# Pooling inputs in two banks of their own, their mask and copy on GpSimd, and the keys' rotation summed after the cross queries

### What is the reference?

```python
h = x @ w_in
xp, q, k, v, xq, gates = jnp.split(h, SPLITS, axis=-1)
q = _rope_partial(q.reshape(b, s, N_Q_HEADS, HEAD_DIM), positions)
k = _rope_partial(k.reshape(b, s, N_KV_HEADS, HEAD_DIM), positions)
y_pool, new_pool = _pool_branch(xp, pool_prefix, start, pool_mix, pool_scale)
...
y_x = _cross_attention(xq.reshape(b, s, N_X_HEADS, HEAD_DIM), mem_k, mem_v)
merged = (g[:, :, 0] * (y_pool @ w_br_pool) + g[:, :, 1] * (y_swa @ w_br_swa)
          + g[:, :, 2] * (y_x @ w_br_cross))
x = _layer_norm(ALPHA * x + merged @ w_o, ln2_g, ln2_b)
```

### What was edited?

The pooling inputs are written to banks 6 and 7, which TensorE claims by their own counters, in place of banks 0 and 1. GpSimd, not VectorE, multiplies them with the mask and copies the sample's columns into `xb`. VectorE rotates and adds the keys after the cross queries, ahead of the sum of the first queries; before, it did so ahead of the pooling inputs. Two small operations on parameters move from the start of the mixing to the norm before it, ahead of the variance.

```diff
+        XP_BANK = 6
+
+        def stream_bank(n):
+            key = BLOCKS[n][0]
+            return XP_BANK + key[2] if key[0] == "xp" else n % 2
...
             def pool_sums(l):
...
+                pool.wait_ge(cache_in, (l + 1) * 80)
+                nxp = T - off_xp(l)
+                at0 = nxp - n2 - POOL_STATE
+                valid = cst[:, C_VALID + off_xp(l) + at0:C_VALID + off_xp(l) + at0 + POOL_STATE + np2]
+                for c in range(2):
+                    pool.wait_ge(xp_sum, 2 * l + c + 1)
+                    nc.gpsimd.tensor_tensor(xb[:, c, 0:POOL_STATE + np2], xp_at[c][:, at0:at0 + POOL_STATE + np2], valid, ALU.mult)
+                    nc.gpsimd.tensor_copy(xb[:, c, 2 * POOL_STATE + np2:2 * POOL_STATE + np2 + DEC_T],
+                                          xp_at[c][:, nxp - DEC_T:nxp]).then_inc(xp_in, 1)
...
-                    nc.scalar.activation(xp_at[c][:, 0:nxp], bank[AT["xp", l, c] % 2][:, nxp:2 * nxp], ACT.Copy).then_inc(half_copied, 1)
+                    nc.scalar.activation(xp_at[c][:, 0:nxp], bank[XP_BANK + c][:, nxp:2 * nxp], ACT.Copy).then_inc(half_copied, 1)
...
+                if which == 0:
+                    nc.vector.tensor_scalar(par[:, l, P_SCALE:P_SCALE + 2], par[:, l, P_SCALE:P_SCALE + 2], 0.5, None, ALU.mult)
+                    nc.vector.tensor_scalar(small[:, 32:37], par[:, l, P_SINK:P_SINK + 5], -1.0, None, ALU.mult)
                 dve.wait_ge(var_done, i + 1)
...
-                nc.vector.tensor_scalar(par[:, l, P_SCALE:P_SCALE + 2], par[:, l, P_SCALE:P_SCALE + 2], 0.5, None, ALU.mult)
-                nc.vector.tensor_scalar(small[:, 32:37], par[:, l, P_SINK:P_SINK + 5], -1.0, None, ALU.mult)
...
-                    nc.vector.scalar_tensor_tensor(out=t, in0=bank[AT[key] % 2][:, 0:n], scalar=scale, in1=t,
+                    nc.vector.scalar_tensor_tensor(out=t, in0=bank[stream_bank(AT[key])][:, 0:n], scalar=scale, in1=t,
...
-                prep_after(AT["k", l])
-                rope(0, n1, OFF1[l], [(kbuf[:, pad(l):pad(l) + n1 - DEC_T], slice(0, n1 - DEC_T)),
-                                      (kcs[:, WIN:WIN + DEC_T], slice(n1 - DEC_T, n1))])
                 prep_after(AT["v", l])
-                dve.wait_ge(cache_in, (l + 1) * 80)
                 nxp = T - off_xp(l)
-                at0 = nxp - n2 - POOL_STATE
                 for c in range(2):
                     add_half(xp_at[c][:, 0:nxp], ("xp", l, c), nxp, xp_sum)
-                    dve.drain()
-                    valid = cst[:, C_VALID + off_xp(l) + at0:C_VALID + off_xp(l) + at0 + POOL_STATE + np2]
-                    nc.vector.tensor_tensor(xb[:, c, 0:POOL_STATE + np2], xp_at[c][:, at0:at0 + POOL_STATE + np2], valid, ALU.mult)
-                    nc.vector.tensor_copy(xb[:, c, 2 * POOL_STATE + np2:2 * POOL_STATE + np2 + DEC_T],
-                                          xp_at[c][:, nxp - DEC_T:nxp]).then_inc(xp_in, 1)
+                    dve.wait_ge(xp_sum, 2 * l + c + 1)
+                    dve.sem_inc(bank_free[XP_BANK + c], 1)
                     prep_after(AT["xp", l, c])
...
+                dve.wait_ge(cache_in, (l + 1) * 80)
+                rope(0, n1, OFF1[l], [(kbuf[:, pad(l):pad(l) + n1 - DEC_T], slice(0, n1 - DEC_T)),
+                                      (kcs[:, WIN:WIN + DEC_T], slice(n1 - DEC_T, n1))])
                 add_q(0)
...
-                    b = n % 2
+                    b = stream_bank(n)
                     before = BLOCKS[n - 2][0]
-                    if before[0] == "k":
+                    if key[0] == "xp":
+                        claim(b)
+                    elif key == ("xq", l, 0):
                         pe.wait_ge(rope_raw, 5 * l + 1)
-                    elif before[0] == "v":
+                    elif key == ("xq", l, 1):
                         pe.wait_ge(v_raw, l + 1)
-                    elif before[0] == "xp":
-                        pe.wait_ge(xp_sum, 2 * l + before[2] + 1)
```

### What does the profiler show before the change?

The page is one execution under the profiler, slowest core; times in us unless marked ns, Lnnn a source line. Parts: engine busy times, 40 slices in busy tenths (PEclk is TensorE's granted clock), DMA queues, the critical chain, the costliest instruction groups (busy, mean ns, idle before and its releaser), DMA issues.

```text
span 993.9 us, 20291 instructions; the slowest of 8 cores (991.8 to 993.9 us)
## 1 busy us (share of the span) xinstructions
PE 951.0 (96%) x6702; PEld 921.0 (93%) x6702; DVE 691.2 (70%) x1062; ACT 548.3 (55%) x942; POOL 107.5 (11%) x136
## 2 busy tenths in 40 slices
PE   5999999999999999999999999999999899879996
PEld 5999999999998999989999998999998789869996
DVE  4444444446677776988777778777777887888886
ACT  5434333333456675556566556656645667657773
POOL 0000000002450000062000034000013600000000
PEclk9999999999999999999999999999999999989999
DMA  8954444443385448547776866777774998789990
GB/s 252 332 175 149 142 145 131 145 141 126 114 253 165 148 136 190 174 136 241 226 223 212 246 188 191 231 220 224 218 233 119 294 293 286 241 295 330 326 332 21
DMA packets 61909, 204.77 MB, mean 206 GB/s; under 512 B 9648, under 2 KB 11056, under 8 KB 61536
## 3 DMA queue, kind: packets, MB, share of 16 engines
q1 hardware_dynamic: 61808, 203.48, 65.9%
HBM read 201.78 MB, written 1.80 MB: 205 GB/s over the span
## 4 chain that ended last, share of the span: by engine, by line
PE 85%; DVE 5%; issue 4%; DVEq 2%; ACT 2%; DMA 1%; SPq 0%; POOL 0%; ACTq 0%; POOLq 0%
PE psum L1463 28%; PE psum L1453 13%; PE psum L1454 12%; PE psum L1455 12%; PE psum L1465 11%; PE psum L1462 2%; DVE wl L965 2%; ACT wh L616 1%; PE psum L1786 1%; DMA x<-in_x 1%; PE psum L1643 1%; DVEq L969 1%; PE psum L1771 1%; PE psum L1645 1%; PE psum L1738 1%
## 5 line engine op out<-in xcount | busy, mean ns | idle before, releaser
L965 DVE TENSOR_TENSOR wl<-raw,wh 128x1024 fp32r<-128x1024 f32 (+1 forms) x370 | 445.6, 1213 | 175.6 <-ACT wh L616 170.2
L616 ACT ACTIVATE wh<-raw 128x1024 fp32r<-128x1024 f32 (+1 forms) x370 | 378.2, 1034 | 155.9 <-PE psum L1455 95.6
L1463 PE MATMUL psum<-xs,wh 128*128 128x400 f32 (+3 forms) x1040 | 308.9, 365 | 7.6 <-DVE xs L1197 4.2
L1465 PE MATMUL psum<-xs,wl 128*128 128x200 f32 (+3 forms) x910 | 230.1, 253 | 0.0
L1463 PEld LDWEIGHTS psum<-xs,wh 128*128 128x128 f32 x1040 | 188.9, 188 | 15.9 <-issue 15.0
L1465 PEld LDWEIGHTS psum<-xs,wl 128*128 128x128 f32 x910 | 173.5, 191 | 0.1
L1453 PE MATMUL psum<-xs,wh 128*128 128x326 f32 x368 | 117.0, 318 | 10.2 <-DVE xs L1418 10.2
L1454 PE MATMUL psum<-xs,wh 128*128 128x326 f32 x368 | 116.7, 317 | 0.0
L1455 PE MATMUL psum<-xs,wl 128*128 128x326 f32 x368 | 116.1, 315 | 0.0
L1463 PE MATMUL psum<-hs,wh 128*128 128x400 f32 x352 | 104.0, 366 | 0.0
L1465 PE MATMUL psum<-hs,wl 128*128 128x200 f32 x336 | 85.3, 254 | 0.0
(11 more groups left out here) (214 smaller groups left out, 1492.7 us busy)
## 6 DMA issues: line engine op xcount, KB each, us to landing
raw<-in_w SPq DMA_DIRECT2D x346, 512.0 KB, 5.0
raw<-in_w SPq DMA_DIRECT2D x32, 384.0 KB, 4.2
cst<-in_cst SPq DMA_DIRECT2D x1, 1363.0 KB, 15.6
x<-in_x SPq DMA_DIRECT2D x4, 326.0 KB, 8.5
norm_rows<-in_rows SPq DMA_DIRECT2D x2, 576.0 KB
raw<-in_w SPq DMA_DIRECT2D x8, 128.0 KB, 7.7
mem<-in_mem SPq DMA_DIRECT2D x2, 512.0 KB, 14.1
mks<-in_mks SPq DMA_DIRECT2D x2, 256.0 KB, 3.4
```

What stands on the lines that cost most here:

```text
L616: nc.scalar.activation(wh[:, slot(b), 0:cols], landing[ROOM[b]][:, 0:cols], ACT.Copy).then_inc(w_hi, 1)
L965: nc.vector.tensor_tensor(wl[:, slot(b), part], landing[ROOM[b]][:, part], wh[:, slot(b), part].bitcast(F32), ALU.subtract).then_inc(w_lo, 1)
L1463: out = nc.tensor.matmul(both, w[0], v, start=first, stop=last)
L1465: out = nc.tensor.matmul(bank[b][:, 0:n], w[1], v[:, 0, :], start=False, stop=False)
```

### How long did it take before?

| | before |
|---|---|
| median of 3 runs | 995.57 us |
| the profiled execution | 995.47 us |
| its span, slowest core | 993.9 us |
| TensorE busy | 951.0 us (96%) |
| VectorE busy | 691.2 us (70%) |
| ScalarE busy | 548.3 us (55%) |
| GpSimd busy | 107.5 us (11%) |

### Did it help?

New time over old: 1.0047, so close to no change.

The kernel became slower. The median is 1000.87 us against 995.57 us before; the ratio is 1.0047, with a 95% interval of 1.0033 to 1.0060, that is 4.7 us (0.0047 x 995.57). The ratio leaves two disturbed executions of the changed kernel out, which are still counted in its median. The forecast was 994.2 us, in a range of 992.4 to 996.0, and gave slower by over 0.2% a chance of 0.08.

What follows compares the result with a forecast made beforehand. TensorE, busy 96%, could win only its short waits, with VectorE setting the gain: second layer 0.8 + 0.6 = 1.4 us, about 1.0 after the norm's 0.4 delay, first layer 0.4, together 1.4 us; 994.2 us, between 992.4 and 996.0.

Steps and rivals of the forecast that it cites:

- The rotation is only moved: VectorE in the second layer: the keys' rotation, some 1.3 us, is only moved in front of the query sums.
- TensorE's 2.1 and 0.4 us fall away at once: TensorE's waits for the keys' sum (second layer, 2.1 us) and the keys' copy (first layer, 0.4 us) vanish at once.
- VectorE sets what is kept: 1.4 us: Second layer: TensorE arrives early and waits for VectorE, whose savings set the gain, 0.8 + 0.6 = 1.4 us.
- the 0.4 us for the first layer: Gain forecast for the first layer, where TensorE hardly waits: 0.4 us.
- the 0.8 us that mask and copy on GpSimd should save: VectorE, second layer: without the 0.30 us mask and its small copy, some 0.4 us saved for each of two chunks.
- the 0.6 us of idle time: VectorE, second layer: most of 1.23 us idle for the keys' rotation is saved, ScalarE's copies keeping about half; 0.6 us.
- without idle time up to the last query sum: Second layer: from 778 us VectorE has no idle time up to the last query sum.
- The two small operations delay the norm by 0.4 us: Second layer: two small operations (the first 0.40 us) ahead of the variance delay that norm by about 0.4 us.
- The way to a slower kernel, priced at 996.5 us: Freed idle time unused, moved rotation delays second layer's first query sum by 1.3 us; about 996.5 us, slower chance 0.08.

### Why was the prediction wrong?

The main cause of the measured 4.7 us is the keys' rotation on VectorE behind the cross queries. That move alone, in the kernel before, gave a ratio of 1.0070; the change without it gave 1.0003. The step of the forecast that failed is that the rotation, some 1.3 us, "is only moved" and so costs nothing. It costs in three ways, of which the next three paragraphs tell.

**"The rotation is only moved".** The forecast took it as work that changes places on VectorE at no cost. In its old place it ran where VectorE had nothing else to do: in the changed kernel's first layer VectorE idles 1.57 us there. In the new place VectorE has hardly a gap (0.18 and 0.23 us) and TensorE waits for it, so the work is added to the path. It also grew in the first layer, from 1.51 to 2.38 us, with GpSimd's pooling sums running beside it. In the first layer, on the two cores whose clock stayed up, the second scores (the second group of attention scores on TensorE) started 1.1 us later than before, 34.65 us after the first product of the keys instead of 33.5. In the second layer the order by itself cost less: with the keys' product in another bank the second scores came 0.3 us later than before on five cores (31.9 after 31.6).

**A bank that two users share.** The forecast looked only at the sums that TensorE waited for, and did not ask who else needs what the rotation holds. Its product lies in bank 2, and TensorE writes the first scores there. TensorE stood still 2.4 us in the first layer and 3.8 us in the second. With that product in bank 3 those waits vanished; TensorE waited 1.2 and 2.0 us for the query sum instead, and in the means of the cores the second scores came 1.1 us earlier in the first layer and 1.7 us in the second. The ratio was 1.0028 (1.0015 to 1.0041) instead of 1.0047 (1.0033 to 1.0060), a difference that the times alone do not settle.

**TensorE's clock.** It had no term in the forecast. Behind the waits at the first scores the granted clock fell from 1.00 to 0.50, the lower of its two levels (2.4 and 1.2 GHz), for 3 to 7 us: in the first layer on six of eight cores, in the second on all eight. Before the change it did so in these stretches only on three cores in the second layer, behind the wait of 2.1 us for the keys' sum. In the first layer this costs 1.1 us on average. In the second, the way from the first scores to the rotation of queries 0 took 4.6 us instead of 3.0, and of those 1.6 us TensorE later made up a part. The Trainium skill, "TensorE: Matmul & The Clock Gate", Part 1, "What's actually happening", says that the throttled state is the default and that activity lifts it; the trace agrees, with 0.50 behind a stop and 1.00 again while TensorE works on, though behind the same stop of 2.4 us two cores kept 1.00.

**"TensorE's 2.1 and 0.4 us fall away at once".** This held, for the waits ahead of the pooling inputs. TensorE started the cross queries 1.1 us earlier in the first layer, where 0.4 had been named, and 3.6 us earlier in the second (3.2 on the cores whose clock had stayed up). None of it was kept at the first scores.

**"VectorE sets what is kept: 1.4 us".** That VectorE sets it was right; the size was not. Even with the rotation in its old place nothing was gained (1.0003, 0.9993 to 1.0014). Of the 0.4 us for the first layer 0.1 was left there (second scores after 33.4 us instead of 33.5), behind a wait of 1.4 us for a bank that had been 0.4 to 0.7 us. For the second layer two terms were wrong. The first is the 0.8 us that mask and copy on GpSimd should save. From one pooling sum to the next VectorE took 1.96 us before in the first layer (282.67 to 284.63) and 2.08 us after. It now waits 0.27 us for its own semaphore, and the weight split behind it takes 1.51 us instead of 1.22. With mask and copy back on VectorE, and the rotation in its old place, the split took 1.22 again and the distance was 2.06 us. That kernel was all the same slower, 1.0031 (1.0018 to 1.0044) against 1.0003: TensorE waited 2.7 us instead of 2.2 for the cross queries' sum, and 1.9 us instead of 1.6 at the end of the first layer's mixing, each time with a fall of the clock on more cores. So mask and copy on GpSimd do win time, but not as the 0.4 us for each chunk; why those waits are shorter stays open. The Trainium skill, "SBUF — State Buffer", "Who interferes with whom", says that an operation of VectorE with two inputs in SBUF contends with one of GpSimd that reads SBUF, and that "Issue order, not op shape, decides who blocks". The trace fits that: GpSimd's mask started at 280.91, the split behind it at 281.03, and the split took 0.29 us longer.

The second is the 0.6 us of idle time: won at most on cores whose clock stayed up, where the second scores in the second layer came 0.4 us earlier. On the others the early TensorE stopped for 2.2 us in one piece, for the cross queries' sum, where it had stopped for 2.1 and 0.7 us in two, the clock fell on seven cores instead of three, and the second scores came up to 1.9 us later. The forecast also read VectorE as without idle time up to the last query sum; it had two short pauses of 0.23 us there, which change nothing.

**"The two small operations delay the norm by 0.4 us".** The direction held, the size did not: from the start of the last weight split to the variance operation took 1.28 us after and 1.14 before, so 0.14 us. The 0.40 us was the duration of one operation alone, and such durations overlap: the two now start 0.07 us apart.

**The way to a slower kernel, priced at 996.5 us.** It named the right part, the moved rotation, but put its cost at the first query sum of the second layer. There that sum came 0.1 us later (22.4 us after the first product of the keys, 22.3 before on the cores whose clock had stayed up); in the first layer it came 1.9 us later (24.4 after 22.5). It priced neither the bank nor the clock, and so came out about 4 us too low.

### What carries over to other kernels?

Before work is moved behind other work on an engine, list all that it holds, above all the bank that it reads, and look who claims it next; a wait that the profile doesn't show can be as near as the next claim: here bank 2 cost TensorE no wait at the first scores before, and 2.4 and 3.8 us after. An idle gap on an engine is a good place for work, and work that sits beside such a gap is the last to be moved into a busy stretch. Waits of TensorE should be priced with what the clock does behind them: several short ones can be cheaper than one of the same sum (the clock fell on three cores with stops of 2.1 and 0.7 us, on seven with one of 2.2).

### What did the runs show of the hardware?

The clock behind a wait differs from core to core in one execution. In the two stretches of the change it stayed at 1.00 on all cores behind waits of 1.2 and 1.4 us. It fell on three of eight behind one of 2.1 us before the change, on all eight behind one of 2.0, on four behind one of 2.2 and on seven behind another of 2.2, on six behind one of 2.4, and on all eight behind those of 2.7 and 3.8 us. Elsewhere in the same kernels shorter waits were enough. At the start of the first layer's second SwiGLU, at about 437 us, TensorE waits 1.35 us; in the kernel before the clock fell behind it on four cores of eight, and in the changed one on three. At about 851 us it waits 1.7 us, and the clock fell on five cores before and on seven after. At about 409 us it waits 1.6 us, and it fell on none in either; where that wait was 1.9 us it fell on five. Core 1 in the kernel before, behind the 1.35 us that end at 437.25:

```profile
438.00:441.00 3.00, 2.79 (x12) 2.74 (x12) 3.00 (x10) 2.01 (x5) 0.00 (x0) 0.59 1.01 404
```

So the length of a wait alone does not decide it.

In the changed kernel a core with the low clock took 1.1 to 2.6 us longer through the first layer's stretch than one without. The metric is the slowest of eight cores, and so it takes the worst of these: in the kernel with the rotation in its old place and mask and copy on VectorE the mean span was 1.6 us above that of before and the time 3.1 us above.

A small operation of VectorE beside GpSimd can take several times as long: after the change, the copy of 128x8 to `xq_s` took 0.80 us beside GpSimd's first pooling sum (284.81 to 285.76 us), and 0.20 us for the next chunk, where GpSimd ran another operation.
